# Cached keys turned block by block in SBUF, their scores as 32-row matmuls, and more buffers around them

## The edit

VectorE transposes each page of keys in place, in blocks of 32 by 32, so TensorE no longer turns pages and nothing copies them from PSUM. A block of 32 dimensions of one head then lies on 32 partitions for a quarter of the positions in each page, and the scores of one sequence become sums over four blocks, of matmuls with 32 rows and 256 columns; the quarters are taken in two halves, each on two PSUM banks. The queries go through DRAM to be repeated on the four groups of 32 partitions. The logits of a sequence are made in four instructions. The turned probabilities and the attention outputs get two banks each; there are five places for probabilities where there were four, and the two lags are four and five slots. The first units of the output weights load after the last cached scores, as their place now holds keys. Cut to its core:

```diff
+    DB = HD // R
     NU = NH * QT
-    NPS = 4
-    TURN_LAG, VALUE_LAG = 3, 4
+    NPS = 5
+    TURN_LAG, VALUE_LAG = 4, 5
...
-        kcT, _, o = at("kcT", [P, 2, NKV, 4 * P], F32, o)
+        k_even, _, o = at("k_even", [P, NPG, KVC], F32, o)
         sprob, _, o = at("sprob", [P, PAST + NS], F32, o)
-        k_low, _, o = at("k_low", [P, 4, KVC], F32, o)
+        q_rows, _, o = at("q_rows", [P, DB, NB, NKV, RQ], F32, o)
         v_new, _, o = at("v_new", [NS, KVC], F32, o)
         gate_even, _, o = at("gate_even", [P, 2 * QT - 1, P], F32, o)
+        probs_more, _, o = at("probs_more", [P, SEQ], F32, o)
...
-        k_high, _, o = at("k_high", [P, 4, KVC], F32, vT_at)
-        assert o <= vT_at + 4 * NKV * T
+        k_odd, _, o = at("k_odd", [P, NPG, KVC], F32, vT_at)
+        assert vT_at + 4 * NKV * T == w_raw_at
...
+        q_store = nc.dram_tensor("q_store", [P, NB * NH * DS], F32).ap()
...
-        SCORE_BANK, PAGE_BANK, PT_BANK, OUT_BANK, SEQ_BANK = 0, 2, 4, 5, 6
+        SCORE_BANK, PT_BANK, OUT_BANK, SEQ_BANK = 0, 2, 4, 6
+
+        def seq_part(i):
+            return ps[:, SEQ_BANK + i % 2, (i // 2) * NPG * R:(i // 2 + 1) * NPG * R]
+
+        def out_part(u):
+            return ps[:, OUT_BANK + u // 2 % 2, (u % 2) * P:(u % 2 + 1) * P]
...
+            if u % NPS == NPS - 1:
+                return probs_more[:]
...
-            for u in range(U_O, U_O + 2):
-                k = u - U_O
-                load_unit(u // 4, u % 4, cols(w_o_v, k % 2, (k // 2) * P))
...
+                if b == 1:
+                    sp.wait_ge(kv_turned, 5)
+                if b >= 2:
+                    sp.wait_ge(seq_scored, b - 1)
+                sp.dma_start(k_pages(b)[:, p, :], kp[bass.ds(reg, 1)].rearrange("o p f -> p (o f)")
                              ).then_inc(page_loaded[p], 16)
...
+            sp.wait_ge(q_stored, Q_STORED)
+            for j in range(DB):
+                sp.dma_start(q_rows[:, j].rearrange("p b g r -> p (b g r)"),
+                             q_store[j * R:(j + 1) * R, :].unsqueeze(0).to_broadcast([P // R, R, NB * NH * DS])
+                             ).then_inc(q_loaded, 16)
...
+                    if b == NB - 1:
+                        sp.wait_ge(seq_scored, NB)
+                        for k in range(2):
+                            load_unit((U_O + k) // 4, (U_O + k) % 4, cols(w_o_v, k, 0))
...
+            nc.gpsimd.tensor_copy(q_all.rearrange("p (b n i) -> p b n i", b=NB, i=DS),
+                                  kq[:, NKV:NKV + NH, SEQ:T].rearrange("p n (b i) -> p b n i", i=DS)
+                                  ).then_inc(q_packed, 1)
+            pool.wait_ge(q_packed, 1)
+            pool.dma_start(q_store, q_all).then_inc(q_stored, 16)
...
-                nc.scalar.copy(pT_of(u)[:, 0:w], ps[:, PT_BANK, 0:w]).then_inc(pT_made, 1)
+                nc.scalar.copy(pT_of(u)[:, 0:w], ps[:, PT_BANK + u % 2, 0:w]).then_inc(pT_made, 1)
...
-            def take_kT(n):
-
-                b, p = n // NPG, n % NPG
-                act.wait_ge(k_turned, n + 1)
-                if p % 4 == 0 and b:
-                    act.wait_ge(half_scored, 2 * b + p // 4 - 1)
-                nc.scalar.copy(kcT[:, p // 4, :, (p % 4) * P:(p % 4 + 1) * P],
-                               ps[:, PAGE_BANK, :].rearrange("p (g n) -> p g n", g=NKV)).then_inc(kcT_act, 1)
-
...
             for u in range(NU + VALUE_LAG):
+                if u >= TURN_LAG and u - TURN_LAG < NU:
+                    take_pT(u - TURN_LAG)
...
-                for n in pages_of(u):
-                    if n % 2 == 0:
-                        take_kT(n)
-                if u >= TURN_LAG and u - TURN_LAG < NU:
-                    take_pT(u - TURN_LAG)
...
-            def take_kT(n):
+            def turn_page(n):
 
                 b, p = n // NPG, n % NPG
-                dve.wait_ge(k_turned, n + 1)
-                if p % 4 == 1 and b:
-                    dve.wait_ge(half_scored, 2 * b + p // 4 - 1)
-                nc.vector.tensor_copy(kcT[:, p // 4, :, (p % 4) * P:(p % 4 + 1) * P],
-                                      ps[:, PAGE_BANK + 1, :].rearrange("p (g n) -> p g n", g=NKV)).then_inc(kcT_dve, 1)
+                dve.wait_ge(page_loaded[p], 16 * (b + 1))
+                nc.vector.transpose(out=k_pages(b)[:, p, :], in_=k_pages(b)[:, p, :]).then_inc(k_turned, 1)
...
             def s_logits(b):
 
-                dve.wait_ge(half_scored, 2 * b + 2)
-                dve.wait_ge(s_logit, 2 * b + 1)
-                nc.vector.tensor_tensor_reduce(out=sprob[:, 0:PAST], in0=psf[:, SEQ_BANK * 512:SEQ_BANK * 512 + PAST],
-                                               in1=c_dec[:, b % 2], scale=-SCALE,
-                                               scalar=s_least[:], op0=ALU.add, op1=ALU.min, accum_out=s_nmax[:, b % 2]
-                                               ).then_inc(s_logit, 1)
+                dve.wait_ge(seq_scored, b + 1)
+                dve.wait_ge(s_logit, (DB + 1) * b + 1)
+                logits_of = sprob[:, 0:PAST].rearrange("p (n i r) -> p i n r", i=DB, r=R)
+                gates_of = c_dec[:, b % 2].rearrange("p (n i r) -> p i n r", i=DB, r=R)
+                for i in range(DB):
+                    least = s_least[:, (b + i) % 2:(b + i) % 2 + 1]
+                    nc.vector.tensor_tensor_reduce(out=logits_of[:, i],
+                                                   in0=seq_part(i).rearrange("p (n r) -> p n r", r=R),
+                                                   in1=gates_of[:, i], scale=-SCALE, scalar=least, op0=ALU.add,
+                                                   op1=ALU.min, accum_out=s_nmax[:, b % 2] if i == DB - 1 else
+                                                   s_least[:, (b + i + 1) % 2:(b + i + 1) % 2 + 1]).then_inc(s_logit, 1)
+                    if i < DB - 1:
+                        dve.wait_ge(s_logit, (DB + 1) * b + i + 2)
...
-                        take_kT(n)
+                    turn_page(n)
...
                 if u == 0:
-                    pe.wait_ge(head_std, NKV + NH)
-                else:
-                    pe.wait_ge(pT_made, u)
+                    pe.wait_ge(acc_free[1], T_O // 2)
+                if u >= 2:
+                    pe.wait_ge(pT_made, u - 1)
                 for j in range(t + 1):
-                    ins = pe.transpose(ps[:, PT_BANK, j * P:(j + 1) * P], probs_of(u)[:, j * P:(j + 1) * P], ident[:])
+                    ins = pe.transpose(ps[:, PT_BANK + u % 2, j * P:(j + 1) * P], probs_of(u)[:, j * P:(j + 1) * P], ident[:])
...
+                    pe.wait_ge(head_std, NKV + NH)
...
-                if u >= 2:
-                    pe.wait_ge(out_evac, u // 2)
+                if u >= 4:
+                    pe.wait_ge(out_evac, u // 2 - 1)
                 for j, tile in enumerate(KEY_TILES[t]):
-                    ins = pe.matmul(ps[:, OUT_BANK, (u % 2) * P:(u % 2 + 1) * P], v_of(u, tile),
+                    ins = pe.matmul(out_part(u), v_of(u, tile),
                                     pT_of(u)[:, j * P:(j + 1) * P], start=j == 0, stop=j == t)
...
-            def turn_page(n):
-
-                b, p = n // NPG, n % NPG
-                if n == 0:
-                    pe.wait_ge(acc_free[1], T_O // 2)
-                if n >= 2:
-                    pe.wait_ge(kcT_dve if n % 2 else kcT_act, n // 2)
-                pe.wait_ge(page_loaded[p], 16 * (b + 1))
-                for g in range(NKV):
-                    ins = pe.transpose(ps[:, PAGE_BANK + n % 2, g * P:(g + 1) * P], k_slot(p)[:, g * P:(g + 1) * P], ident[:])
-                ins.then_inc(k_turned, 1)
-
             def score_seq(b):
-                k = b % 2
-                pe.wait_ge(kcT_act, NPG // 2 * (b + 1))
-                pe.wait_ge(kcT_dve, NPG // 2 * (b + 1))
-                pe.wait_ge(q_packed, b + 1)
+
+                pe.wait_ge(k_turned, NPG * (b + 1))
                 if b:
                     pe.wait_ge(s_out, b)
                 else:
                     pe.wait_ge(kv_act, 5)
                     pe.wait_ge(kv_dve, 5)
-                for half in range(2):
-                    for g in range(NKV):
-                        ins = pe.matmul(ps[g * R:(g + 1) * R, SEQ_BANK + half, :], q_pack[:, k, g, :], kcT[:, half, g, :],
-                                        start=True, stop=True)
-                    ins.then_inc(half_scored, 1)
+                    pe.wait_ge(q_loaded, Q_LOADED)
+                for pair in range(2):
+                    if pair:
+                        pe.wait_ge(half_scored, b + 1)
+                    for j in range(DB):
+                        for i in (2 * pair, 2 * pair + 1):
+                            rows = slice(i * R, (i + 1) * R)
+                            for g in range(NKV):
+                                cols = slice((g * DB + j) * R, (g * DB + j + 1) * R)
+                                ins = pe.matmul(seq_part(i)[g * R:g * R + RQ], q_rows[rows, j, b, g, :],
```

(59 more changed lines are left out.)

## What the kernel has to compute

```python
k_all = jnp.concatenate([gather_past(cache_k[i], page_table), ks_], axis=1)
v_all = jnp.concatenate([gather_past(cache_v[i], page_table), vs], axis=1)
mix_p = fox_attention(qp, kp, vp, c_p, c_p, 0, FOX_Q_BLOCK)
mix_s = fox_attention(qs, k_all, v_all, c_s[:, past_len:], c_s, past_len, qs.shape[1])
# in fox_attention, for each block of queries:
s = jnp.einsum('btkgd,bskd->bkgts', qi, k) * scale
logits = s + (cqi[..., :, None] - ck[..., None, :])      # cumulative forget gates
p = jax.nn.softmax(jnp.where(causal, logits, -jnp.inf), axis=-1)
out = jnp.einsum('bkgts,bskd->btkgd', p, v)
```

## Where the time went without the edit

| | |
|---|---|
| median of 3 runs | 2125.02 us |
| the profiled execution's own time | 2121.33 us |
| its span | 2119.7 us |
| PE busy (TensorE matmul) | 2079.3 us, 98% |
| DVE busy (VectorE) | 1561.5 us, 74% |
| ACT busy (ScalarE) | 1030.6 us, 49% |
| POOL busy (GpSimd) | 306.7 us, 14% |
| DMA traffic | 299.59 MB, mean 141 GB/s |
| granted TensorE clock, mean | 0.997 |

### Its profile

The page is one execution under the profiler, slowest core; times in us unless marked ns, Lnnn a source line. Parts: engine busy times, 40 slices in busy tenths (PEclk is TensorE's granted clock), DMA queues, the critical chain, the costliest instruction groups (busy, mean ns, idle before and its releaser), DMA issues.

```text
span 2119.7 us, 43285 instructions
## 1 busy us (share of the span) xinstructions
PE 2079.3 (98%) x16771; PEld 2025.9 (96%) x16771; DVE 1561.5 (74%) x2425; ACT 1030.6 (49%) x1959; POOL 306.7 (14%) x489
## 2 busy tenths in 40 slices
PE   9999999998999999999999999999999999999999
PEld 7999997777999999999999999989999999999999
DVE  6766653444433898888888888898878788888876
ACT  6333324656322555555555555565455554555554
POOL 2410002544011331111111111110000000000000
PEclk9999999999999999999999999999999999999999
DMA  6323335872233254545454545495555545454563
GB/s 169 97 83 91 93 90 207 278 258 83 81 88 89 58 142 125 166 125 166 125 165 125 165 125 165 125 280 156 147 145 140 152 138 146 141 146 135 165 171 107
DMA packets 436567, 299.59 MB, mean 141 GB/s; under 512 B 17586, under 2 KB 407444, under 8 KB 436420
## 3 DMA queue, kind: packets, MB, share of 16 engines
q1 hardware_dynamic: 423284, 265.41, 44.4%
q0 software_dynamic: 13088, 32.26, 4.5%
q10 hardware_dynamic: 48, 0.02, 0.0%
HBM read 259.16 MB, written 38.47 MB: 140 GB/s over the span
## 4 chain that ended last, share of the span: by engine, by line
PE 84%; DVE 6%; DMA 4%; issue 3%; ACT 2%; POOL 0%; SPq 0%; DVEq 0%; ACTq 0%; POOLq 0%
PE ps L2408 10%; PE ps L2411 10%; PE ps L2410 10%; PE ps L2470 8%; PE ps L2472 8%; PE ps L2471 8%; PE ps L2069 7%; PE ps L2070 7%; PE ps L2073 7%; DMA d_raw<-u_rows 3%; DVE w_lo L1883 1%; PE ps L2248 1%; PE ps L2274 1%; PE ps L2288 1%; PE ps L2322 1%
## 5 line engine op out<-in xcount | busy, mean ns | idle before, releaser
L2470 PE MATMUL ps<-d_fac,w_hi 128*128 128x272 f32 x1792 | 523.5, 292 | 11.8 <-DVE w_lo L1883 6.7
L2472 PE MATMUL ps<-d_fac,w_lo 128*128 128x272 f32 x1792 | 518.1, 289 | 0.0
L2471 PE MATMUL ps<-d_fac,w_hi 128*128 128x272 f32 x1792 | 516.4, 288 | 0.0
L2470 PEld LDWEIGHTS ps<-d_fac,w_hi 128*128 128x128 f32 x1792 | 337.1, 188 | 17.9 <-issue 13.2
L2069 PE MATMUL ps<-act_lo,w_hi 128*128 128x272 f32 x1280 | 349.3, 291 | 1.7 <-DVE act_lo L1635 1.7
L2070 PE MATMUL ps<-act_hi,w_hi 128*128 128x272 f32 x1280 | 346.0, 289 | 0.0
L2471 PEld LDWEIGHTS ps<-d_fac,w_hi 128*128 128x128 f32 x1792 | 337.7, 188 | 0.0
L2472 PEld LDWEIGHTS ps<-d_fac,w_lo 128*128 128x128 f32 x1792 | 337.1, 188 | 0.0
L2073 PE MATMUL ps<-act_hi,w_lo 128*128 128x272 f32 x1280 | 265.9, 289 | 0.0
L2069 PEld LDWEIGHTS ps<-act_lo,w_hi 128*128 128x128 f32 x1280 | 241.6, 189 | 5.2 <-issue 3.8
L2070 PEld LDWEIGHTS ps<-act_hi,w_hi 128*128 128x128 f32 x1280 | 241.5, 189 | 0.0
(11 more groups left out here) (292 smaller groups left out, 4401.0 us busy)
## 6 DMA issues: line engine op xcount, KB each, us to landing
w_raw<-in_w_up SPq DMA_DIRECT2D x128, 512.0 KB, 6.5
w_raw<-in_w_down SPq DMA_DIRECT2D x100, 512.0 KB, 4.9
w_raw<-in_w_qkv SPq DMA_DIRECT2D x48, 512.0 KB, 3.8
u_rows<-t_buf POOLq DMA_DIRECT2D x128, 136.0 KB, 2.1
d_raw<-u_rows SPq DMA_DIRECT2D x31, 544.0 KB, 4.0
w_raw<-in_w_o SPq DMA_DIRECT2D x32, 512.0 KB, 4.0
v_page<-in_cache_v SPq DMA_DIRECT2D x64, 256.0 KB, 5.2
d_raw<-u_rows SPq DMA_DIRECT2D x31, 408.0 KB, 5.6
```

The source lines that it names most:

```text
L2470: pe.matmul(out, wh[:, c % 4], lo, start=start and c == 0, stop=False, skip_group_check=not start)
L2471: pe.matmul(out, wh[:, c % 4], hi, start=False, stop=False, skip_group_check=not start)
L2472: ins = pe.matmul(out, wl[:, c % 4], hi, start=False, stop=c == UC - 1, skip_group_check=not start)
```

## Measured

New time over old: 1.0084, so slower.

The changed kernel takes 2142.18 us (median of 4 runs, 2139.78 to 2144.72) against 2124.36 us: a ratio of 1.0084 with a 95% interval of 1.0069 to 1.0099. It is 17.8 us slower. In the two profiled executions the attention stage, from TensorE's first scores to its last product with the values, grows from 200.0 us (334.8 to 534.8) to 220.6 us (336.3 to 556.9), and the span by 20.5 us. So the whole loss lies in this stage. (The profiled execution of the kernel before, 2121.3 us, is shorter than that kernel's median by 3 us, which is why the profiles differ by more than the medians.)

The account below looks back on a forecast made before the run. The prediction took TensorE to bound the attention stage, busy 142.7 of 150 us. Its terms, -28.2 + 14.8 + 3 + 1 - 2 = -11.4 us, gave 2113 us, range 2104 to 2131 us.

Parts of the forecast that it names:

- The work on TensorE: Attention stage: 256 key-page transposes leave, -28.2 us; cached scores take 3.7 us a sequence instead of 1.85, +14.8 us over 8 sequences.
- VectorE's price: Attention stage: 64 transposes at a copy's time each (689 ns), about +22 us net on VectorE, still under 100 us, no limit.
- The way to slower: Cached scores: row groups take turns, 16 rounds, 7.4 us a sequence, +44.4 us, about 2143 us; any slowdown over 0.2% had 0.14.
- +3 us: Start of the attention stage: 1 MB of replicated queries loads ahead of the first key page, lengthening an existing 1.9 us wait.
- -2 us: Attention stage: second banks for turned probabilities and outputs take back part of TensorE's idle 7.3 us.
- +1 us: End of the attention stage: one more slot of drain adds this much time.
- The DMA share: Attention stage, milder risk: 8% shorter, it asks for about 0.97 where it was 0.90, so some gain is waited away.

## Looking back

### Why the prediction was wrong

The main cause of the 17.8 us is that TensorE lost only 11.4 us of work in the attention stage and gained 22.6 us of waits, most of them in two new places: 10.6 us behind narrow loads of the queries at the start, and 15.7 us in the chain of the sampled sequences. It also spent 27 us more at half clock, 13.7 us of it from the first of these waits on. Undoing the two waits, with the new score matmuls and VectorE's transposes left as they are, took the kernel from 2142.2 to 2124.8 us, the time before.

**The work on TensorE: right.** The forecast took 28.2 us of transposes away and put 3.7 us for the scores of a sequence in place of 1.85, by letting two row groups and four column groups work side by side. The trace shows 3.95 us, so -11.4 us where the sum had -13.4. The Trainium skill, "TensorE: Matmul & The Clock Gate", Part 3 on packing small matmuls, says that tiles in different row and column groups compute at the same time. The trace agrees: 64 matmuls of 256 columns in 3.95 us are 8 rounds of 0.49 us, not 16.

**VectorE's price: right.** The forecast priced a key page's transpose on VectorE like a copy. A 128 by 512 transpose in blocks took 700 ns, a copy 689 ns.

**The way to slower: right time, wrong mechanism.** The forecast gave about 2143 us to the case that two row groups take turns, with 7.4 us for a score block. They did not take turns: the block took 3.95 us. That 2143 lies within 1 us of the measured 2142.2 us is luck. The slower cases that the forecast named were this one and a DMA limit; neither was a wait in a chain of engines, nor the clock.

**"+3 us" for loading the queries: the first failed term.** Their 1 MB ahead of the first key page was to cost 3 us; at the 265 to 287 GB/s that the stage moved before it would be about 4 us. The four loads repeat 32 rows four times, with the repeat as outermost dimension, and ran at about 100 GB/s with a DMA share of about 0.3. The key pages came behind them: VectorE waited 10.7 us for the first, and with VectorE in order, TensorE waited 10.6 us for the prompt logits that VectorE makes behind that page. With the queries moved behind the pages the kernel took 2140.6 us, with a 7.0 us wait at the first cached scores. With the same bytes in the same place, but in transfers whose outermost dimension is 32, it took 2131.3 us, 10.9 us less, and the wait of 10.6 us was 0.9 us. The Trainium skill, "DMA: Bandwidth & Descriptors", Rules for kernel authors, says that a leading zero-stride broadcast of c copies confines a DMA to at most c engines. The trace agrees: in 4 us in which little but these loads moved the DMA share was 0.27, and 4 of 16 engines would be 0.25. The diff showed that shape, and the forecast should have read it.

**"-2 us" of recovered idle time: the second failed term, with the wrong sign.** The forecast let second PSUM banks take back 2 of TensorE's 7.3 idle us. A sampled sequence's scores, logits, exponential and turned probabilities hand over from engine to engine on fixed slots. Taking page transposes out of the slots brings TensorE to the fourth step sooner, while VectorE's part grew from one instruction of 1.3 us to four that take 2.0 us, behind a page transpose of 0.7 us; which of these weighs most was not separated. TensorE then waits about 2 us in each of 8 sequences, 15.7 us. The waits moved with the order on ScalarE, to the copy of the turned probabilities: 14.7 us there, and 2142.9 us in all, with that copy put back behind the slot's exponential as before the change; 10.4 us there, and 2137.4 us, with the sequence's exponential first in the slot and its logits ahead of the page. They went only when VectorE's logits came ahead of the page transpose and ScalarE's exponential stood between the copy and the slot's own exponential: 3.2 us, and 6.5 us less time. Adding the terms as if each microsecond taken from TensorE came off the time was the fault: in the kernel before, with three quarters of most page transposes simply left out, 20.5 us of work gave only 7.7 us, and TensorE waited 10.4 us more. What the second banks and the extra slot ("+1 us") are worth by themselves no run shows.

**The clock: missing from the sum.** At 347 us, after 5 us without a matmul, the granted clock fell to 0.5, its lower level of 1.2 GHz, and it rose again at 360.8 us, when TensorE had worked without a pause since 355.4 us. It was at that level for 34.1 us of the stage, against 6.8 us before. Of the 27.3 us more, 7.7 passed while TensorE stood still; the other 19.6 did half the work they would have done at 2.4 GHz, a loss of 9.8 us. The Trainium skill, "TensorE: Matmul & The Clock Gate", Part 1, says that an idle TensorE falls to 1.2 GHz and has to be busy again to come back; the trace agrees for the fall at 347 us and the rise at 360.8 us. But the stretch of 10.2 us from 384.7 us began after waits of only 1.2 and 0.7 us, 0.4 us into a block of small matmuls, and what sets it off is open. In the kernel with both waits undone, doubling the columns of these matmuls left the time as it was (2124.5 against 2124.8 us) and the mean clock too (0.9915 against 0.9924, ten executions each). The sum of the waits does not order the kernels either: with three quarters of most page transposes left out of the kernel before, TensorE waited 24.5 us and the mean clock over five executions was 0.9954, against 0.9958 with all of them; with both waits undone in the changed kernel it waited 21.9 us, less, and the clock was lower, 0.9924. The waits are those of one execution each, so this shows only that their sum does not account for the clock; what else in the changed kernel lowers it no run isolates.

**The DMA share: not tested.** The forecast feared that a stage 8% shorter would raise the 0.90 of its busiest stretch, 370 to 400 us, to 0.97. The stage grew instead, and that stretch had 0.85. What cost time was not the share but the shape of four loads.

### What to carry to other kernels

Before counting work taken from the fullest engine as gain, follow one round of the longest chain that crosses engines in that stage and ask whether the engine will now arrive early: what filled its time was also cover, and here only 7.7 of 20.5 us came through even in the simplest case. Read the access pattern of every new transfer, not just its bytes: an outermost dimension of 4 cost 11 us for 1 MB here. When an order is changed on one engine, look for the same wait at its neighbours before calling it gone. And a profile is one execution: before a difference of the clock between two profiles is believed, compare the granted clock of all executions of both kernels.

### What the runs showed of the hardware

A block of the small score matmuls ran at half clock too, and its price is plain: 7.13 us in the changed kernel where the same block takes 4.02 us. The timeline of TensorE shows the two:

```profile
384.35 7.13 PE L2318 MATMUL ps<-k_odd,q_rows 32*16 32x256 f32 x128 [0.71 <-DVE k_odd L1605]
...
428.08 4.02 PE L2318 MATMUL ps<-k_odd,q_rows 32*16 32x256 f32 x128
```

A matmul of 32 rows and 256 columns takes 374 ns with 16 as with 32 columns of weights. VectorE's transpose of 128 by 512 float32 in place, in blocks of 32 by 32, costs 700 ns, 11 ns more than its copy of such a tile out of PSUM (689 ns).

The four narrow loads also held up the wide ones issued right behind them: the key pages took 12.9 us (median) from issue to landing in the changed kernel, and 5.7 us with the same 1 MB in transfers whose outermost dimension is 32.
